# Delta-rule levels streamed over the 64 columns that a level can change, with each stationary matrix cut into two column halves

**Profile.** The page is one execution under the profiler, slowest core; times in us unless marked ns, Lnnn a source line. Parts: engine busy times, 40 slices in busy tenths (PEclk is TensorE's granted clock), DMA queues, the critical chain, the costliest instruction groups (busy, mean ns, idle before and its releaser), DMA issues. The chain is left out here.

```text
span 2477.1 us, 30437 instructions
## 1 busy us (share of the span) xinstructions
PE 2329.3 (94%) x11198; PEld 1802.2 (73%) x11198; DVE 1001.8 (40%) x1403; ACT 799.2 (32%) x1226; POOL 967.8 (39%) x477
## 2 busy tenths in 40 slices
PE   6878979899998999999889999999999999999999
PEld 4648857678875788877667778887776447788887
DVE  4837524332213753775363333333045443333300
ACT  4231136322223222222324332222265443323211
POOL 3410035454442653554222355553434002555543
PEclk8978999999999999999989999999999689999999
DMA  2210011132322233353472323233221001233322
GB/s 97 94 46 19 1 55 46 61 98 93 97 84 66 93 111 111 125 159 119 137 247 76 91 89 98 93 103 94 84 85 60 1 1 60 85 96 98 103 94 92
DMA packets 69504, 214.37 MB, mean 87 GB/s; under 512 B 15536, under 2 KB 22576, under 8 KB 67376
## 3 DMA queue, kind: packets, MB, share of 16 engines
q1 hardware_dynamic: 60768, 197.30, 25.3%
q10 hardware_dynamic: 8656, 15.98, 1.8%
HBM read 196.21 MB, written 18.87 MB: 87 GB/s over the span
## 5 line engine op out<-in xcount | busy, mean ns | idle before, releaser
L1156 POOL TENSOR_TENSOR w_lo<-w_raw,w_hi 128x1024 fp32r<-128x1024 f32 (+2 forms) x299 | 765.4, 2561 | 1097.6 <-ACT w_hi L1310 1097.4
L603 PE MATMUL ps<-h_hi,w_hi 128*128 128x512 f32 x1536 | 618.0, 402 | 57.5 <-POOL w_lo L1156 25.2
L1310 ACT ACTIVATE w_hi<-w_raw 128x1024 fp32r<-128x1024 f32 (+2 forms) x299 | 329.6, 1103 | 936.6 <-PE ps L603 884.0
L603 PE MATMUL ps<-h_lo,w_hi 128*128 128x512 f32 x1536 | 604.5, 394 | 0.0
L603 PE MATMUL ps<-h_hi,w_lo 128*128 128x512 f32 x1536 | 604.2, 393 | 0.0
L603 PEld LDWEIGHTS ps<-h_hi,w_hi 128*128 128x128 f32 x1536 | 292.1, 190 | 145.3 <-issue 49.7
L603 PEld LDWEIGHTS ps<-h_lo,w_hi 128*128 128x128 f32 x1536 | 292.6, 190 | 62.7 <-issue 4.4
L603 PEld LDWEIGHTS ps<-h_hi,w_lo 128*128 128x128 f32 x1536 | 292.2, 190 | 62.4
L603 PE MATMUL ps<-e_hi,w_hi 128*128 128x512 f32 x352 | 140.9, 400 | 1.6 <-POOL w_lo L1156 1.6
L603 PE MATMUL ps<-e_hi,w_lo 128*128 128x512 f32 x352 | 139.7, 397 | 0.0
L603 PE MATMUL ps<-e_lo,w_hi 128*128 128x512 f32 x352 | 139.4, 396 | 0.0
(11 more groups left out here) (412 smaller groups left out, 3376.9 us busy)
## 6 DMA issues: line engine op xcount, KB each, us to landing
w_raw<-in_w SPq DMA_DIRECT2D x267, 512.0 KB, 3.5
w_raw<-in_w SPq DMA_DIRECT2D x32, 704.0 KB, 4.0
w_raw<-in_w SPq DMA_DIRECT2D x12, 768.0 KB, 4.3
scratch_l<-stage ACTq DMA_DIRECT2D x16, 256.0 KB, 2.3
scratch_c<-p_buf ACTq DMA_DIRECT2D x8, 512.0 KB, 3.3
l_all<-scratch_l SPq DMA_DIRECT2D x4, 1024.0 KB, 6.0
c_pow<-scratch_c SPq DMA_DIRECT2D x4, 1024.0 KB, 7.4
toep<-scratch_t SPq DMA_DIRECT2D x4, 1024.0 KB, 9.6
```

The costliest lines, as they stand in the source:

```text
L603: mm = pe.matmul(out, w[:, slot, w0 + k, 0:m], o[:, k0 + k, :], start=first and k == 0 and n == 0, stop=last and k == k_n - 1 and n == 2)
L1156: pool.tensor_tensor(w_lo[:, slot, 0:k_n, :], w_raw[:, slot, 0:k_n, :], w_hi[:, slot, 0:k_n, :], ALU.subtract).then_inc(lo_done, 1)
L1310: act.activation(w_hi[:, slot, 0:k_n, :], w_raw[:, slot, 0:k_n, :], ACT.Copy).then_inc(hi_done, 1)
```

**Starting point.**

| what | value |
|---|---|
| median of 3 runs | 2478.64 us (2476.25 to 2479.43) |
| profiled execution, its time | 2479.22 us |
| profiled execution, its span | 2477.1 us |
| PE busy over the span | 2329.3 us, 94% |
| DVE busy over the span | 1001.8 us, 40% |
| ACT busy, POOL busy | 799.2 us, 967.8 us |

**Reference program.**

```python
decay = exp(where(tri, g[..., :, None] - g[..., None, :], -inf))
a_kk = where(strict, einsum("bnhcd,bnhed->bnhce", k_beta, k) * decay, 0.0)
lhs = a_kk + eye(CHUNK)
rhs = concatenate([v_beta, k_beta * exp(g)[..., None]], axis=-1)
sol = triangular_solve(lhs, rhs, left_side=True, lower=True, unit_diagonal=True)
u, w = sol[..., :dv], sol[..., dv:]
a_qk = where(tri, einsum("bnhcd,bnhed->bnhce", q, k) * decay, 0.0)
```

**Patch.** A level changes only the columns of `Tm` in the first halves of its 2w-wide blocks, and the columns of `Um` in the second halves, 64 each. The new kernel streams only these, and splits each product's stationary matrix into columns 0 to 63 and 64 to 127, whose results go to partitions 0 to 63 and 64 to 127 of the same PSUM columns. The level's mask moves behind the first product and is applied by VectorE as it leaves PSUM, in place of ScalarE's copy. For this the masks are transposed on TensorE and copied by ScalarE. GpSimd clears the other 64 columns of `Xm` in each step. The triangle masks go into the exponent, by one operation in place of two multiplications per chunk. The identity is written into `Tm` and `Um` by ScalarE after the last key product, and they lie at a new place.

```diff
+        def halves(t, w, odd):
+            return t.rearrange("p (b q) -> p b q", q=2 * w)[:, :, odd * w:odd * w + w]
+        def tu_part(c, w):
+            r = 2048 + w
+            both = TU[:, SEQ * c:SEQ * c + 2 * r].rearrange("p (t r) -> p t r", r=r)[:, :, 0:SEQ]
+            return both.rearrange("p t (b q) -> p t b q", q=2 * w)[:, :, :, 0:w]
...
 # TensorE
                 pe.wait_ge(gc_in, 16)
+                for n in range(4):
+                    tr = pe.transpose(ps[:, 7, cs(n)], gc[:, 2 + n, :], ident[:, :])
+                tr.then_inc(lev_done, 1)
...
                 tr.then_inc(cols_done, 1)
+                pe.wait_ge(lev_copied, 1)
+                for n in range(4, LEVELS):
+                    tr = pe.transpose(ps[:, 7, cs(n - 4)], gc[:, 2 + n, :], ident[:, :])
+                tr.then_inc(lev_done, 1)
...
+                def half_product(n):
+                    c, w = n % NCH, 1 << n // NCH
                     if n >= NCH:
                         pe.wait_ge(tu_done, n - NCH + 1)
                     if n >= 2:
                         pe.wait_ge(xs_done, n - 1)
                     for h in range(GH):
-                        mm = pe.matmul(ps[:, 2 + n % 2, cs(h)], AM[:, c, h, :], Tm[:, c, h, :], start=True, stop=True)
+                        for m in (slice(0, 64), slice(64, P)):
+                            mm = pe.matmul(ps[m, 2 + n % 2, 64 * h:64 * h + 64].rearrange("p (b q) -> p b q", q=w),
+                                           akk[:, c, h, m], halves(Tm[:, c, h, :], w, 0), start=True, stop=True)
                     mm.then_inc(x_done, 1)
+                def update(n):
+                    c, w, b = n % NCH, 1 << n // NCH, 4 + n % 2
+                    pe.wait_ge(xs_done, n + 1)
+                    pe.wait_ge(xz_done, n + 1)
+                    if n >= 2:
+                        pe.wait_ge(tu_done, n - 1)
+                    if n < NCH * (LEVELS - 1):
+                        for h in range(GH):
+                            for m in (slice(0, 64), slice(64, P)):
+                                pe.matmul(ps[m, b, 64 * h:64 * h + 64].rearrange("p (b q) -> p b q", q=w),
+                                          Um[:, c, h, m], halves(Xm[:, c, h, :], w, 0), start=True, stop=True)
+                    for h in range(GH):
+                        for m in (slice(0, 64), slice(64, P)):
+                            mm = pe.matmul(ps[m, b, 256 + 64 * h:320 + 64 * h].rearrange("p (b q) -> p b q", q=w),
+                                           Xm[:, c, h, m], halves(Um[:, c, h, :], w, 1), start=True, stop=True)
+                    mm.then_inc(dtu_done, 1)
+                pe.wait_ge(eye_done, 2)
+                pe.wait_ge(akk_done, NCH)
...
 # GpSimd
+                pool.wait_ge(tok_done, NCH)
+                for n in range(NCH * LEVELS):
+                    c, w = n % NCH, 1 << n // NCH
+                    if n >= NCH:
+                        pool.wait_ge(dtu_done, n - NCH + 1)
+                    pool.memset(halves(Xm[:, c].rearrange("p h n -> p (h n)"), w, 1), 0.0).then_inc(xz_done, 1)
 # ScalarE
-                for n in range(NCH * LEVELS):
...
-                    act.activation(Xm[:, n % NCH].rearrange("p h n -> p (h n)"), ps[:, 2 + n % 2, :], ACT.Copy)\
-                       .then_inc(xs_done, 1)
+                act.wait_ge(kq_done, NCH)
+                for t in (Tm, Um):
+                    act.activation(t.rearrange("p c h n -> p (c h) n"),
+                                   ident[:, :].unsqueeze(1).to_broadcast([P, NCH * GH, P]), ACT.Copy).then_inc(eye_done, 1)
...
 # VectorE
+                not_past = gc[:, 0, :]
+                link(dve.tensor_scalar(not_past, not_past, -1.0, -NEG, ALU.add, ALU.mult))
...
-                        ins = dve.tensor_scalar(stage[:, c % 2, cs(h)], Gb[:, h, cs(c)], gcol[:, c, h:h + 1], 0.0,
-                                                ALU.subtract, ALU.min)
+                        ins = dve.scalar_tensor_tensor(out=stage[:, c % 2, cs(h)], in0=Gb[:, h, cs(c)],
+                                                       scalar=gcol[:, c, h:h + 1], in1=not_past,
+                                                       op0=ALU.subtract, op1=ALU.min)
...
-                    dve.tensor_tensor(aqk[:, c], aqk[:, c], mask[0], ALU.mult)
...
-                    link(dve.tensor_tensor(akk[:, c], akk[:, c], mask[1], ALU.mult))
...
-                for t in (Tm, Um):
-                    link(dve.tensor_copy(t[:, :, :, :].rearrange("p c h n -> p (c h) n"), eye))
-                def mask_level(n):
...
-                    dve.tensor_tensor(AM[:, c], akk[:, c], lev, ALU.mult).then_inc(am_done, 1)
+                def masked(n):
+                    c, w = n % NCH, 1 << n // NCH
+                    dve.wait_ge(x_done, n + 1)
+                    lev = halves(gc[:, 2 + n // NCH, :], w, 0).unsqueeze(1).to_broadcast([P, GH, P // (2 * w), w])
+                    dve.tensor_tensor(Xm[:, c].rearrange("p h (b q) -> p h b q", q=2 * w)[:, :, :, 0:w],
+                                      ps[:, 2 + n % 2, 0:256].rearrange("p (h b q) -> p h b q", h=GH, q=w), lev,
+                                      ALU.mult).then_inc(xs_done, 1)
...
-                        dve.tensor_tensor(Tm[:, c], Tm[:, c], heads(ps[:, b, :]), ALU.subtract)
-                    dve.tensor_tensor(Um[:, c], Um[:, c], heads(ps[:, b + 1, :]), ALU.subtract).then_inc(tu_done, 1)
+                        part = tu_part(c, w)
+                        dve.tensor_tensor(part, part, ps[:, b, :].rearrange("p (t b q) -> p t b q", t=2, q=w),
+                                          ALU.subtract).then_inc(tu_done, 1)
...
```

More of the change, by code:

```diff
@@ L165, in build @@
         Gb, Bb = at("Gb", 0, [P, GH, SEQ]), at("Bb", 8192, [P, GH, SEQ])
-        Tm, Um = at("Tm", 0, [P, NCH, GH, P]), at("Um", 8192, [P, NCH, GH, P])
         qkv = at("qkv", 16384, [P, 12, SEQ])
         o_t = at("o_t", 16384, [P, GH, SEQ])
-        Xm = at("Xm", 24576, [P, NCH, GH, P])
+        TU = at("TU", 16384, [P, (3 * NCH - 1) * GH * P + P])
+        Tm, Um = (TU[:, 2048 * n:2048 * n + 2048].rearrange("p (c h n) -> p c h n", c=NCH, h=GH) for n in range(2))
+        Xm = at("Xm", 32768, [P, NCH, GH, P])
         vnew = at("vnew", 24576, [P, 2, GH, P])
-        AM = at("AM", 32768, [P, NCH, GH, P])
         gsil = at("gsil", 40960, [P, GH, SEQ])
@@ L270, in build @@
         dmin_done, dec_done = sem("dmin_done"), sem("dec_done")
-        am_done, x_done, xs_done, dtu_done, tu_done = (
-            sem("am_done"), sem("x_done"), sem("xs_done"), sem("dtu_done"), sem("tu_done"))
+        x_done, xs_done, xz_done, dtu_done, tu_done = (
+            sem("x_done"), sem("xs_done"), sem("xz_done"), sem("dtu_done"), sem("tu_done"))
+        lev_done, lev_copied, eye_done = sem("lev_done"), sem("lev_copied"), sem("eye_done")
         uw_done, u_copied, w_copied = sem("uw_done"), sem("u_copied"), sem("w_copied")
@@ L728, in delta_rule @@
                     mm.then_inc(kq_done, 1)
[L731 to L742, removed]
-                for n in range(NCH * LEVELS):
-                    c = n % NCH
-                    pe.wait_ge(am_done, n + 1)
+                def half_product(n):
+                    c, w = n % NCH, 1 << n // NCH
                     if n >= NCH:
@@ L751, in delta_rule @@
                     for h in range(GH):
-                        mm = pe.matmul(ps[:, 2 + n % 2, cs(h)], AM[:, c, h, :], Tm[:, c, h, :], start=True, stop=True)
+                        for m in (slice(0, 64), slice(64, P)):
+                            mm = pe.matmul(ps[m, 2 + n % 2, 64 * h:64 * h + 64].rearrange("p (b q) -> p b q", q=w),
+                                           akk[:, c, h, m], halves(Tm[:, c, h, :], w, 0), start=True, stop=True)
                     mm.then_inc(x_done, 1)
+                def update(n):
[17 more added lines that the diff above has]
+                for n in range(NCH * LEVELS):
+                    half_product(n)
                     if n:
@@ L1447, in delta_rule @@
                 head_norms(all_tiles(qkv, 2 * GH), 0, 1)
+                act.wait_ge(lev_done, 1)
+                act.activation(gc[:, 2:6, :].rearrange("p n c -> p (n c)"), ps[:, 7, :], ACT.Copy).then_inc(lev_copied, 1)
                 act.wait_ge(kdc_sub, 1)
@@ L1453, in delta_rule @@
                     act.activation(qd[:, h, :], Gb[:, h, :], ACT.Exp).then_inc(qd_exp, 1)
+                act.wait_ge(lev_done, 2)
+                act.activation(gc[:, 6:9, :].rearrange("p n c -> p (n c)"), ps[:, 7, 0:3 * P], ACT.Copy)\
+                   .then_inc(lev_copied, 1)
                 for c in range(NCH):
@@ L1954, in delta_rule @@
                     dec = heads(stage[:, c % 2, :])
-                    mask = [gc[:, n, :].unsqueeze(1).to_broadcast([P, GH, P]) for n in range(2)]
-                    link(dve.tensor_tensor(aqk[:, c], heads(ps[:, 5, :]), dec, ALU.mult))
-                    dve.tensor_tensor(aqk[:, c], aqk[:, c], mask[0], ALU.mult)
```

(24 more changed lines are left out.)

**Forecast.** TensorE was taken as the limit in the levels, before and after. 30 us less in the levels and 5 us ahead of them gave 35 us, all reaching the end: 2443 us, between 2433 and 2457.

**After the run.** New time over old: 0.9822, so faster.

The changed kernel takes 2434.57 us, the median of 4 runs (2433.61 to 2436.11), against 2479.03 us for the kernel before in the same comparison (2476.25 to 2480.62): 44.5 us faster, ratio 0.9822, 95% interval 0.9805 to 0.9839. In microseconds the interval runs from 40 to 48. The profiled spans are 2433.3 us after and 2477.1 us before, 43.8 us apart.

The account below looks back on a forecast made before the run.

Parts of the forecast that it names:

- The step of a level: Delta-rule levels: 24 products of 64 by 64 cost TensorE 24/32 of 2.09 us, put at 1.5 us with waits.
- 28 full steps: Levels: 28 steps at 1.5 us make 42 us; with the start, 44 us in place of 74.5, 30 us less.
- The 2 us set aside for the slow start: Start of the levels, where the clock is still rising: some 2 us more.
- Ahead of the levels: Chunk chains and preparation before the levels: 5 us less in the sum.
- Masks in the exponent: Chunk chain ahead of the levels: two VectorE multiplications of 0.69 us fewer in each of four chunks, 5.5 us gained.
- Identity copies and the first level mask: Ahead of the levels: they leave VectorE, but the levels wait for ScalarE's longer copies; 1 us gained.
- Transposes and their copies: Seven transposes and two ScalarE copies add about 1.5 us.
- all of it reaches the end: Behind the delta rule: nothing depends on anything but TensorE's work there, so the 35 us gain reaches the end: 2443 us.
- the clock stays at 0.5: Levels: short products keep half clock; step 3.0 us, levels 84 us, about 2484 us; chance of slower 0.04.
- the halves do not overlap: Levels: column halves fail to overlap; step 3.0 us, levels 84 us, about 2484 us; chance of slower 0.04.

**Why the prediction was right, and where its sizes were off.**

**The main cause.** The change gains 44.5 us (2434.57 against 2479.03 us), and 34.3 us of it are the 28 level steps, a full one of which shrinks from 2.68 to 1.41 us (levels 74.0 us before, 39.7 us after, in the traces). It takes both parts of the change: streaming 64 columns in place of 128, and cutting each stationary matrix into two halves of 64 columns that run side by side. A product costs the longer of its stream and its load (of the stationary matrix), and each part shortens only one:

| stationary matrix | streamed columns | a step, at full clock where not said | levels |
|---|---|---|---|
| whole, 128 columns (before) | 128 | 2.68 us | 74.0 us |
| two halves side by side | 128 | 2.62 us | 72.2 us |
| whole, clock raised first | 64 | 2.68 us | 71.5 us |
| whole, clock not raised | 64 | clock 0.50: 5.13 us | 136.6 us |
| two halves, both in one half of the array | 64 | 2.80 us | 76.5 us |
| two halves, low ones first, then high ones | 64 | 1.73 us | 48.9 us |
| two halves side by side (the change) | 64 | 1.41 us | 39.7 us |

With halves alone the whole kernel took 2477.6 us, with short streams alone 2530.8 us, and 2469.5 us once four idle products had raised the clock; the kernel before takes 2479 us. The two kernels with short streams also have the change's quicker way to the levels. So a stream of 128 columns holds the pace at 109 ns a pair even when the loads are halved, and a load of 128 columns holds it at 112 ns an instruction even when the streams are halved; at half clock it was 214 ns. The Trainium skill, page "TensorE: Matmul & The Clock Gate", section "LDWEIGHTS (loading the stationary operand)", puts a weight load at its columns divided by 1.2 in ns: an estimate of 107 ns for 128 columns. The 112 ns at full clock are within 5% of that, the 214 ns at half clock twice that. The two halves overlap, 29.4 ns an instruction against 58 ns when both go to the same partitions. That agrees with the Trainium skill, page "TensorEngine Tiling (Array Packing)", section "Key Properties", by which different tiles of the array can load and multiply in parallel.

**How near it was.** The prediction was 2443 us, between 2433 and 2457: a gain of 35 us, of which 30 us in the levels and 5 us ahead of them. Measured were 44.5 us, so the time lies 1.6 us inside the lower bound. Of the 9.5 us that were not forecast 4.3 us are in the levels, 1.5 us ahead of them and some 3 us far behind them.

**The step of a level: right, sized a little high.** The prediction took the cost of a 64 by 64 product from 64 instructions of the same form in the state-space part (2.09 us) and wrote 1.5 us a step, "with its waits". Its own sum, 24/32 of 2.09 us, is 1.57 us, so it rounded down and left no room for waits. Measured 1.41 us, and no waits came. The 2.09 us hold the end of the last instruction; what counts is the distance of the starts, 29.7 ns there, or 1.42 us a step. Against the 1.5 us it used, 28 x 0.09 = 2.5 us.

**The last level: the term that was missed.** The prediction multiplied 28 full steps. The last four have no correction of the inverse, so they have two groups of products, not three: 4 x 0.47 = 1.9 us less. The 2 us set aside for the slow start were right (24 steps of 1.41 and 4 of 0.94 make 37.6 us, measured 39.7 us). So the levels took 39.7 us where 44 us were forecast. Those of the kernel before took 74.0 us where it read 74.5 us. It divided the 72.0 us between the first and the last start by 27 steps and got 2.67 us, near the 2.68 us of a full step by luck: that stretch also holds a slow start of 2.5 us and the four shorter steps.

**Ahead of the levels: forecast 5 us, measured 6.5 us on the span's clock.** The changed kernel begins the broadcast products (which spread the rows of the gates over all partitions) 0.9 us late, and from there to the levels takes 42.85 us in place of 50.23 us, 7.4 us less. The parts:

- Masks in the exponent, forecast 5.5 us: with the masks alone moved, the same stretch shrank by 5.5 us. The size came partly by luck. The sum was eight multiplications of 0.69 us and charged nothing for the subtraction, which became 16 x 65 ns = 1.0 us longer. And the chain did not stay what the prediction said, an alternation of key products and multiplications. Before, VectorE waited 3.1 us for those products in three of four chunks; after, 1.1 us in one chunk, and 2.1 us for ScalarE's exponent in the other three.
- Identity copies and the first level mask, forecast 1 us: from VectorE's last multiplication of `aqk` by the decay to the levels are 3.7 us, against 5.3 us with the masks alone, 1.6 us less. ScalarE's copies still end 1.65 us after `akk`, so the levels wait for them, as forecast.
- Transposes and their copies, forecast to cost 1.5 us: the first four hold the broadcast products back by about 0.5 us. The last three take TensorE 0.7 us, but VectorE is busy scaling the queries until 179.3 us and needs the transposed keys only then, so they cost nothing on the path.

Together 5.5 + 1.6 - 0.5 = 6.6 us. The other 0.4 us of the late start came without any transposes in the kernel with the masks alone too, and 0.3 us were gained before the first chunk for a reason that no run isolates.

**That all of it reaches the end: right.** The prediction said that nothing behind depends on anything but TensorE's work in the delta rule. From the first product with the inverse to the stick-breaking scores the traces run 40.5 to 40.8 us apart throughout. The last 3 us between the profiled spans come later, between 998 and 1322 us, where nothing was changed; the interval of the measurement (40 to 48 us) holds 40.6 as well as 43.8, single executions of the unchanged kernel lay up to 18 us apart, and what makes those 3 us is open.

**The rivals: real, but priced alike.** The prediction named two ways to end slower: the clock stays at 0.5, or the halves do not overlap, either of them at 3.0 us a step and about 2484 us. Made to run in one half of the array, the products took 2.80 us a step and the kernel 2475.2 us, no slower than before. The clock did stay at 0.50 for whole matrices with 64 streamed columns, at 2530.8 us. With the halves side by side it rose 4.2 us after the first level product (0.50 until 208 us, 1.00 from there on).

**What to carry to other kernels.**

Ahead of shortening the streams of small products, ask what the load of the stationary matrix costs: with 128 stationary columns, streams of 64 columns gained nothing over streams of 128 here (2.68 us a step with either). Cut both, the stream and the stationary matrix, and send the two column halves to PSUM partitions 0 to 63 and 64 to 127 in alternation; with the four low halves of a group first and then the four high ones a step took 1.73 us, so the order alone was worth 0.3 us. And read the granted clock of a stretch of short products: TensorE can look busy throughout and be at half speed.

**What the runs showed of the hardware that was not expected.**

The granted clock is not a matter of TensorE having work alone. With 128 stationary columns and 64 streamed ones it stayed at 0.50 (1.2 GHz) for all of 136.6 us, TensorE and its loads being shown busy throughout. In the run with the same products behind four idle ones of 512 columns, it stayed at 1.00 (2.4 GHz) for all of 71.5 us. So the same stretch of work ran at either level, by what the engine had done before it, and four idle products, 4.6 us of array work, were worth 61 us. One of the five executions with the idle products took 2524.2 us at a mean clock of 0.941, near the kernel without them (0.935 to 0.940); what happened in it no trace shows. This bears on the Trainium skill, page "TensorE: Matmul & The Clock Gate", section "What's actually happening", whose table gives full clock to an engine that has been busy. Here the two differ: TensorE was shown busy for 136.6 us and its clock stayed at 0.50.

A second one is that instructions for the other half of the array start ahead of ones that stand before them in the program's order. With the low halves of a group first and then its high ones, a low half of the next group started at 243.59 us, before three high ones that precede it (243.65, 243.70 and 243.76 us), and the step was 1.73 us where 2.3 us or more had been expected if only direct neighbours overlapped.
